# A two-layer encoder on one core: the second mixer's queries, weight sums and output scaling reordered

## Chip, cores and metric

The kernel runs on one NeuronCore of a Trainium2 chip. The metric is the device time of one execution in microseconds (us). Before the change three runs gave a median of 1949.46 us (1948.32 to 1952.08).

## What is computed

Two sequences (512 and 256 tokens, each with 16 learned tokens in front, so 528 and 272) go through two layers of width 1024, in float32. Layer 0 mixes with a bidirectional mLSTM, layer 1 with differential attention; each is followed by a SwiGLU block (FF = 2816). The change touches layer 1's mixer alone:

```python
def diff_attn(xn, w_in, g_q, g_k, ..., g_sub, w_out, lambda_init):
    proj = xn @ w_in
    q = proj[..., :D_QK_W].reshape(B, L, D_HEADS, 2, D_HD)          # 8 heads, 2 x 64
    k = proj[..., D_QK_W:2 * D_QK_W].reshape(B, L, D_HEADS, 2, D_HD)
    v = proj[..., 2 * D_QK_W:].reshape(B, L, D_HEADS, 2 * D_HD)
    q = partial_rope(_rms_f32(q, g_q), cos, sin) * (D_HD ** -0.5)
    k = partial_rope(_rms_f32(k, g_k), cos, sin)
    s = einsum("bhcqd,bhckd->bhcqk", q, k); p = softmax(s)
    a = p[:, :, 0] - lam * p[:, :, 1]
    o = _rms_f32(einsum("bhqk,bhkv->bhqv", a, v), g_sub) * (1.0 - lambda_init)
    return o.reshape(B, L, D_V_W) @ w_out
```

## The kernel before

Large products are made as seven smaller ones each (a Strassen-like scheme: sums of quarters of the weights times sums of quarters of the tokens), and each float32 factor is split in a high and a low part, so that TensorE makes three passes (high x high, high x low, low x high). In layer 1's mixer such a group of seven is called a **job**: `("kv", i)` gives the keys and the values of head i, `("q", i)` the queries of heads 2i and 2i+1. One product `(kind, i, j)`, j = 0 to 6, is 12 matmuls of 128x400 (`mix_product`, L1556); a half of it is 6. `MIX_ORDER` lists all 84 products in the order of TensorE: 14 first ones (`kv 0`, `q 0`), then what `made_in(hd)` puts beside the attention of head hd (three of head 0's go ahead of its attention, `N_AHEAD`).

For product number m:

- SyncE loads quarters of the weights into buffers (`mix_load`, L901): `raw` holds four, `mix_sums` and `mix_more` two each. A load waits until the buffer's last use is over.
- GpSimd adds quarters where a product needs a sum (`factor_sums`, L1118).
- The high part is made by ScalarE up to m = 20 (`mix_high`, L2850), by GpSimd after that (L1134); the low part always by GpSimd (L1138). There are four slots, so number m+4 waits for product m.
- ScalarE copies a finished product out of PSUM (`mix_copy`, L2863) or VectorE adds it to what is there (`mix_add`, L2040/L2042). Two PSUM banks are in turn; a product waits until its bank is read. Queries from `q 1` on are split: four of the seven products in one head (0, 3, 2, 1), three (5, 4, 6) in the next.

Beside this GpSimd issues accumulating DMAs from HBM to HBM, which make the weight sums of layer 1's SwiGLU (`add_for_sum`, L1090 to L1100, `in_sums`): one behind every third product from m = 12 on, 1280 or 1536 KB each.

The attention of a head (`head` in each engine's program) has six query tiles: `attn_scores` (TensorE, L1673/L1678), `maxima` (VectorE, L2496/L2498), `exps` (ScalarE, L3187), `combine` (VectorE, L2505 to L2510), `turn_attention` (TensorE, L1695), `turned` (ScalarE, L3193/L3194), `attend` (TensorE, L1705), `output` (VectorE, L2515), `squared` (ScalarE, L3200). Within head hd also the next head's queries and keys are rotated (`rope_start`, `rope_end`, L2453 to L2465) and squared (`squares_of`, L3146), their squares summed on TensorE (`square_sum`, L1595), roots taken (`key_query_roots`, L3159), inverted and spread (`invert_key_roots`, L2469/L2471), transposed (`turn_key_roots`, L1631) and multiplied into the keys (`normalise_k`, L2489/L2491). The head before is scaled by its own root (`scale_output`, VectorE, L2524) and transposed (`turn_output`, L1656). TensorE walks through 13 places of a head; `beside(place)` puts in the halves of products that `HALVES` gives to it. Every engine runs its list strictly in the order in which it is written.

Of the kernel before, what the change touches and what calls it, by code (L numbers as in the profile page):

```python
# [28 lines left out]
P = 128  # L29
# [152 lines left out]
KV_ORDER = (0, 3, 2, 1, 5, 4, 6)  # L182


def query_pair(hd):

    return hd // 2


def made_in(hd):  # L190

    i, steps = query_pair(hd + 2), [("kv", hd + 1, j) for j in KV_ORDER]
    if hd % 2 == 0 and hd + 3 < D_HEADS:
        return [*steps[0:6], ("q", i, 0), steps[6], ("q", i, 3), ("q", i, 2), ("q", i, 1)]
    if hd % 2:
        i = query_pair(hd + 1)
        return [*steps[0:6], ("q", i, 5), steps[6], ("q", i, 4), ("q", i, 6)]
    return steps
# [13 lines left out]
def split_query(kind, i):  # L212
    return kind == "q" and i > 0


def added(kind, i, j):

    return j in ((3, 5, 4, 6) if split_query(kind, i) else (3, 5, 4))
# [6 lines left out]
def mix_bank(kind, i, j):  # L225

    if kind == "kv":
        return 6 if j in (0, 2, 4, 6) else 7
    if i == 0:
        return 4 if j in (0, 2, 4, 6) else 5  # L230
    return 6 if j == 3 else 7


def mix_opens(kind, i, j):

    return j in ((0, 3, 5, 4) if split_query(kind, i) else (0, 3, 1))


def freed_by(kind, i, j):

    if split_query(kind, i):
        return {0: ("kv", 2 * i - 1, 5), 3: ("kv", 2 * i - 1, 6), 2: ("q", i, 0), 1: ("q", i, 2),
                5: ("kv", 2 * i, 5), 4: ("q", i, 5), 6: ("q", i, 4)}[j]
    if j in (2, 1, 5, 4, 6):
        return kind, i, {2: 0, 1: 3, 5: 1, 4: 2, 6: 4}[j]
    if kind == "q" or i == 0:
        return None
    if i == 1:
        return "kv", 0, {0: 6, 3: 5}[j]
    if i % 2 == 0:  # L250
        return "q", query_pair(i), {0: 3, 3: 1}[j]
    return {0: ("kv", i - 1, 6), 3: ("q", query_pair(i - 1), 6)}[j]
# [5 lines left out]
S_FIRST, S_SECOND, B_MORE, B_LAST = 4, 5, 6, 7  # L258


def factor_steps():
# [14 lines left out]
    steps = {**whole("kv", 0, 0, 2, B_MORE, B_LAST), **whole("q", 0, 1, 3, 0, 2)}  # L276
    a, b, c, e = 1, 3, 0, 2
    for i in range(1, D_HEADS):
        steps.update(whole("kv", i, a, b, c, e))
    for i in range(1, D_HEADS // 2):  # L280
        steps.update(whole("q", i, a, b, c, e))
        steps["q", i, 5] = (b, [(a, w00), (b, w01), (second, w10), (first, w11)],
                            [(a, a, second), (b, b, first), (b, b, a)])
# [3071 lines left out]
```

## Time and profile before

| | us |
|---|---|
| runs, median (3) | 1949.46 |
| profiled execution | 1946.94 |
| its span, first to last instruction | 1945.0 |
| TensorE matmul busy in the span | 1867.3 (96%) |
| VectorE / ScalarE / GpSimd busy | 1277.2 / 929.5 / 1323.1 |

The span is what the trace shows; the profiled execution's own time is 1.94 us longer. TensorE is busy nearly throughout, so time is lost where it idles and where its granted clock is halved. Positions are microseconds from the start of the span: the second mixer begins at about 911 and its last head ends at about 1390.

### The profile page before, as it was taken

The page shows a single profiled execution, that of the slowest core. Times are in us where ns is not written, and L with a number is a line of the kernel's source. Part 1 is how long each engine was busy: PE and PEld are TensorE (multiplying, and loading weights), DVE is VectorE, ACT ScalarE, POOL GpSimd, SP SyncE. Part 2 cuts the span into 40 slices and gives each one's busy share as a digit, 9 for nine tenths or more (in the row PEclk, how much of TensorE's full clock was granted, in tenths as well). Part 3 has the DMA queues.
Part 4 walks back from the last instruction along what each step waited for, and adds up shares of the span by engine and source line. Part 5 has one row for each costly group of instructions (what it writes and reads, how often), then busy time and mean ns, then how long its engine had stood idle before and what let it go on. Part 6 is the DMA issues. An engine that isn't in the chain of part 4 may idle for free. (4 is left out here: it accounts for less than half of the span.)

```text
span 1945.0 us, 31468 instructions
## 1 busy us (share of the span) xinstructions
PE 1867.3 (96%) x10741; PEld 1754.6 (90%) x10741; DVE 1277.2 (66%) x2120; ACT 929.5 (48%) x1997; POOL 1323.1 (68%) x1741
## 2 busy tenths in 40 slices
PE   9999999999999999998769999989999999999999
PEld 8888889999999999998748777777789999999998
DVE  6756657777576766578426667776577665757563
ACT  6544444454444454546325454545455454545453
POOL 4453453677778786886738788773349787878885
PEclk9999999999999999998869899998999999999999
DMA  7899997368797977843356676753424444353534
GB/s 258 270 235 242 226 247 213 108 151 220 198 275 201 272 198 251 235 125 125 91 103 143 117 153 122 149 104 67 126 75 133 119 125 136 111 146 103 154 113 130
DMA packets 389163, 319.43 MB, mean 164 GB/s; under 512 B 15196, under 2 KB 329343, under 8 KB 388759
## 3 DMA queue, kind: packets, MB, share of 16 engines
q1 hardware_dynamic: 358464, 247.51, 42.0%
q0 software_dynamic: 28416, 69.21, 19.9%
q8 instruction: 82, 1.34, 0.3%
q10 hardware_dynamic: 2134, 0.82, 0.2%
q14 instruction: 67, 0.54, 0.1%
HBM read 308.58 MB, written 147.32 MB: 234 GB/s over the span
## 5 line engine op out<-in xcount | busy, mean ns | idle before, releaser
L1308 PE MATMUL ps<-sx,wh 128*128 128x400 f32 (+1 forms) x2044 | 530.9, 341 | 0.9 <-POOL wl L1147 0.5
L1147 POOL TENSOR_TENSOR wl<-raw,wh 128x256 fp32r<-128x256 f32 (+1 forms) x432 | 354.8, 853 | 96.7 <-ACT wh L2702 95.3
L1308 PEld LDWEIGHTS ps<-sx,wh 128*128 128x128 f32 x2044 | 373.7, 188 | 3.1 <-ACT gt_first L2717 0.9
L1308 PE MATMUL ps<-sx,wl 128*128 128x400 f32 (+1 forms) x1022 | 348.0, 340 | 0.0
L1147 POOL TENSOR_TENSOR wl<-raws,wh 128x256 fp32r<-128x256 f32 x328 | 281.3, 902 | 91.9 <-ACT wh L2702 91.6
L1074 POOL CAST wh<-raw 128x256 fp32r<-128x256 f32 x156 | 65.5, 461 | 259.3 <-PE ps L1223 187.0
L1308 PE MATMUL ps<-fx,wh 128*128 128x400 f32 (+1 forms) x904 | 236.4, 343 | 3.7 <-POOL wl L1147 3.4
L2127 DVE TENSOR_TENSOR h<-h,ps 128x400 f32<-128x400 f32 (+1 forms) x280 | 154.0, 560 | 127.8 <-PE ps L1308 127.7
L1556 PE MATMUL ps<-sx,wh 128*128 128x400 f32 x672 | 209.4, 386 | 17.5 <-ACT q_sq L3146 5.4
L1308 PEld LDWEIGHTS ps<-sx,wl 128*128 128x128 f32 x1022 | 192.2, 188 | 0.0
L2702 ACT ACTIVATE wh<-raw 128x512 fp32r<-128x512 f32 (+2 forms) x268 | 142.3, 535 | 100.9 <-PE ps L1308 86.8
L2702 ACT ACTIVATE wh<-raws 128x512 fp32r<-128x512 f32 (+2 forms) x202 | 108.3, 537 | 157.4 <-PE ps L1308 149.9
L1308 PEld LDWEIGHTS ps<-fx,wh 128*128 128x128 f32 x904 | 165.1, 189 | 5.0 <-DVE h L2127 4.0
L1308 PE MATMUL ps<-fx,wl 128*128 128x400 f32 (+1 forms) x452 | 154.2, 341 | 0.0
L1556 PEld LDWEIGHTS ps<-sx,wh 128*128 128x128 f32 x672 | 129.0, 204 | 25.2 <-issue 6.8
L1308 PE MATMUL ps<-sx,w5h 128*128 128x400 f32 (+1 forms) x532 | 138.3, 341 | 0.3 <-ACT gt L2717 0.3
L1078 POOL TENSOR_TENSOR wl<-raw,wh 128x256 fp32r<-128x256 f32 x156 | 128.7, 854 | 3.2
L1556 PE MATMUL ps<-sx,wl 128*128 128x400 f32 x336 | 125.1, 372 | 0.0
L3187 ACT ACTIVATE wk<-ps,nb,qkr 128x528 f32<-128x528 f32 (+1 forms) x96 | 68.3, 716 | 105.8 <-DVE nb L2498 105.6
L1147 POOL TENSOR_TENSOR w5l<-raw,w5h 128x256 fp32r<-128x256 f32 x112 | 95.0, 870 | 24.9 <-ACT w5h L2702 24.7
L1223 PE MATMUL ps<-xh,wh 128*128 128x272 f32 (+2 forms) x384 | 102.5, 345 | 0.0
L1223 PE MATMUL ps<-xl,wh 128*128 128x272 f32 (+2 forms) x384 | 101.4, 342 | 0.0
(393 smaller groups left out, 4221.2 us busy)
## 6 DMA issues: line engine op xcount, KB each, us to landing
in_sums<-in_ffn_w_in_dram SPq DMA_DIRECT2D x16, 1536.0 KB, 10.6
raw<-in_sums SPq DMA_DIRECT2D x96, 256.0 KB, 3.1
in_sums<-in_ffn_w_in_dram SPq DMA_DIRECT2D x16, 1280.0 KB, 7.8
raw<-in_ffn_w_in_dram SPq DMA_DIRECT2D x80, 256.0 KB, 3.0
raws<-in_sums SPq DMA_DIRECT2D x80, 256.0 KB, 3.0
raw<-out_sums SPq DMA_DIRECT2D x120, 128.0 KB, 2.6
raws<-in_ffn_w_in_dram SPq DMA_DIRECT2D x52, 256.0 KB, 3.2
raw<-in_d_w_in_dram SPq DMA_DIRECT2D x52, 256.0 KB, 3.4
```

The costliest lines, as they stand in the source:

```text
L1074: ins = pool.tensor_copy(wh[:, slot, c], raw[:, slot, c])
L1078: ins = pool.tensor_tensor(wl[:, slot, c], raw[:, slot, c], wh[:, slot, c].bitcast(F32), ALU.subtract)
L1147: ins = pool.tensor_tensor(slot_of(n, 1)[:, c], raw_of(n)[:, c], slot_of(n, 0)[:, c].bitcast(F32), ALU.subtract)
L1223: mm = pe.matmul(out, w[:, slot, k * P:(k + 1) * P], x(k)[:, a:b], start=(k + q == 0), stop=(k == k_tiles - 1 and q == 2), skip_group_chec ...
L1308: mm = pe.matmul(product_bank(layer, s, j), slot_of(n, low_w)[:, k * P:(k + 1) * P], x, start=(j in OPENS and k + q == 0), stop=(k == tile ...
L1556: mm = pe.matmul(ps[:, mix_bank(kind, i, j), 0:HT], mix_weight(m, low_w)[:, p * P:(p + 1) * P], sx[0][:, p * NPROD + j, low_x, :], start=( ...
L2127: ve.tensor_tensor(part, part, product_bank(layer, s, j), ALU.add if result_of(s, j)[0] >= 4 else ALU.subtract).then_inc(out_read, 1)
L2702: sc.activation(slot_of(n, 0)[:, 0:columns], raw_of(n)[:, 0:columns], ACT.Copy).then_inc(prod_hi, 1)
L3187: sc.activation(prob(i, c)[:, 0:keys], scores_of(i)[:, c, :], ACT.Exp, bias=nb[:, i, c:c + 1], scale=qkr[:, odd, 2 * i + c:2 * i + c + 1], ...
```

## The change

1. **Whole query jobs in one stream.** `JOBS` lists the jobs (kv 1, q 1, kv 2, kv 3, q 2, ...), each with all seven products in a row; `PER_HEAD` cuts the stream for the heads. Head 0 gets 13 products instead of 11, head 5 gets 8 instead of 10. Jobs take turns in the two PSUM banks.
2. **Queries early.** VectorE rotates the next head's queries behind its first `combine`, not behind the third output. TensorE sums the queries' squares in place 6 and the keys' in place 7 (the other way round before), and the end of a head is ordered anew.
3. **ScalarE scales** the outputs of heads 0 to 5.
4. **First sums on VectorE.** The eight additions for `kv 0` and `q 0` go from GpSimd to VectorE (one instruction of 512 columns each). `q 0` gets two buffers of its own (`mix_early`).
5. **High parts:** ScalarE makes them up to m = 15 (`N_HIGH = 16`), and copies a product ahead of making the next high part.
6. **Later sums:** `add_for_sum` begins at m = 17.

```diff
-KV_ORDER = (0, 3, 2, 1, 5, 4, 6)
+JOBS = (("kv", 1), ("q", 1), ("kv", 2), ("kv", 3), ("q", 2), ("kv", 4), ("kv", 5), ("q", 3), ("kv", 6), ("kv", 7))
+PER_HEAD = (13, 10, 11, 10, 11, 8, 7)
...
-                if m >= N_FIRST + N_AHEAD + KP:
+                if m >= N_HIGH:
                     pool.wait_ge(mix_done, m - 3)
...
-                if m >= 12 and m % 3 == 0 and m // 3 - 4 < 4 * N_PART - 2:
-                    add_for_sum(1, m // 3 - 4)
+                if m >= N_FIRST + N_AHEAD and (m - N_FIRST - N_AHEAD) % 3 == 0 and (m - N_FIRST - N_AHEAD) // 3 < 4 * N_PART - 2:
+                    add_for_sum(1, (m - N_FIRST - N_AHEAD) // 3)
...
-                if not last:
-                    turn_key_roots(hd + 1, 0)
-                beside(9, (2, 4, 5))
-                if not last:
+                beside(9, (2, 4, 5))
+                if not last:
+                    turn_key_roots(hd + 1, 0)
+                    turn_attention(hd, 4, first)
+                    beside(11)
                     turn_key_roots(hd + 1, 1)
-                beside(10, (2, 5, 6))
-                turn_attention(hd, 4, first)
-                if not last:
+                    attend(hd, odd, 4)
                     attn_scores(hd + 1, even, 0)
...
+                rope_start(0, qx)
                 combine(hd, 1)
+                rope_end(0, qx, g)
...
+            weight_sums(4)
             mix_add(("kv", 0, 3))
             mix_add(("q", 0, 3))
+            weight_sums(6)
+            weight_sums(7, 6)
...
             for m in range(N_FIRST):
-                mix_high(m + 4)
                 if not added(*MIX_ORDER[m]):
                     mix_copy(MIX_ORDER[m])
+                if m + 4 < N_HIGH:
+                    mix_high(m + 4)
...
             first_roots(1)
-            for m in range(N_FIRST, N_FIRST + N_AHEAD):
-                mix_high(m + 4)
             sc.wait_ge(lam_sums, 2)
```

The order of the instructions at the three places that matter follows; in brackets stand the semaphores that an instruction waits for. First ScalarE just ahead of head 0's attention, before (`wh` high parts, `h`, `wk` queries and keys, `qk` roots, `lam` the scalar lambda, `nb` the negative maximum):

```order
L2850 ACTIVATE wh<-mix_sums 128x512 [waits gate_x,mix_done]
L3146 ACTIVATE q_sq<-h 128x768 [waits mix_added]
L2850 ACTIVATE wh<-mix_sums 128x512 [waits gate_x,mix_done]
L2863 ACTIVATE h<-ps 128x384 [waits mix_done]
L2863 ACTIVATE wk<-ps 128x400 [waits mix_done]
L3165 ACTIVATE qk<-ps 128x12 [waits qks_done]
L2850 ACTIVATE wh<-mix_sums 128x512 [waits gate_x,mix_done]
L2850 ACTIVATE wh<-raw 128x512 [waits gate_x,mix_raw_in0,mix_done]
L2850 ACTIVATE wh<-raw 128x512 [waits gate_x,mix_raw_in1,mix_done]
L3314 ACT_TABLE_LOAD
L3314 ACTIVATE lam<-lam 128x2 [waits lam_sums]
L3187 ACTIVATE wk,sums<-ps,nb,qkr 128x528 [waits nb_ready] x2
```

and after:

```order
L2885 ACTIVATE wh<-raw 128x512 [waits gate_x,mix_raw_in1,mix_done]
L3197 ACTIVATE qk<-ps 128x16 [waits qks_done]
L2885 ACTIVATE wh<-raw 128x512 [waits gate_x,mix_raw_in3,mix_done]
L3178 ACTIVATE q_sq<-h 128x768 [waits mix_added]
L2895 ACTIVATE h<-ps 128x384 [waits mix_done]
L2895 ACTIVATE wk<-ps 128x400 [waits mix_done]
L3197 ACTIVATE qk<-ps 128x12 [waits qks_done]
L3372 ACT_TABLE_LOAD
L3372 ACTIVATE lam<-lam 128x2 [waits lam_sums]
L3228 ACTIVATE wk,sums<-ps,nb,qkr 128x528 [waits nb_ready] x2
```

Five high parts (the L2850 rows of `mix_sums` and of `raw` numbers 0 and 1) are gone from the way to the first exponentials.

Next TensorE at the end of head 1, before (`key_roots` the spread inverse roots, L1695 `turn_attention` of tile 4, L1556 half a product):

```order
L1631 MATMUL ps<-cst,key_roots 128x128 [waits lt_ready]
L1631 MATMUL ps<-cst,key_roots 128x128 x3
L1556 MATMUL ps<-sx,wh 128x400 [waits mix_split,mix_added]
L1556 MATMUL ps<-sx,wh 128x400
L1556 MATMUL ps<-sx,wl 128x400
L1556 MATMUL ps<-sx,wh 128x400 x2
L1556 MATMUL ps<-sx,wl 128x400
L1631 MATMUL ps<-cst,key_roots 128x128 [waits kn_part]
L1631 MATMUL ps<-cst,key_roots 128x128
L1631 MATMUL ps<-cst,key_roots 128x16 x2
L1695 MATMUL ps<-cst,wk 128x128 [waits a_ready,o_ready]
L1695 MATMUL ps<-cst,wk 128x128
```

and after (L1616, L1680 and L1537 are the same lines in the changed file):

```order
L1616 MATMUL ps<-cst,key_roots 128x128 [waits lt_ready]
L1616 MATMUL ps<-cst,key_roots 128x128 x3
L1680 MATMUL ps<-cst,wk 128x128 [waits a_ready,o_ready]
L1680 MATMUL ps<-cst,wk 128x128
L1680 MATMUL ps<-cst,wk 16x128
L1537 MATMUL ps<-sx,wh 128x400 [waits mix_split,mix_copied]
L1537 MATMUL ps<-sx,wh 128x400
L1537 MATMUL ps<-sx,wl 128x400
L1537 MATMUL ps<-sx,wh 128x400 x2
L1537 MATMUL ps<-sx,wl 128x400
L1616 MATMUL ps<-cst,key_roots 128x128 [waits kn_part]
L1616 MATMUL ps<-cst,key_roots 128x128
```

The half product that lay between the two transposes of the roots lies ahead of the first one now (just above these rows), and `turn_attention` follows that first transpose directly.

Last VectorE at the end of head 1, before, up to the spread roots (the first five rows are the queries' rotation):

```order
L2456 TENSOR_TENSOR swapped<-swapped,sq 128x512 [waits vstep]
L2456 TENSOR_TENSOR swapped<-swapped,sq 128x256
L2463 TENSOR_TENSOR wk<-wk,cq 128x512 [waits qsq_ready]
L2463 TENSOR_TENSOR wk<-wk,cq 128x256
L2465 TENSOR_TENSOR wk<-wk,swapped 128x768 [waits vstep]
L2505 RECIPROCAL rsum<-sums 128x2 [waits probs_ready]
L2507 SCALAR_TENSOR_TENSOR ratio<-sums,lam,rsum 128x1 [waits vstep]
L2510 SCALAR_TENSOR_TENSOR wk<-wk,ratio 128x272 [waits vstep]
L2042 SCALAR_TENSOR_TENSOR wk<-ps,wk 128x128 [waits mix_copied,mix_done]
L2042 SCALAR_TENSOR_TENSOR wk<-ps,wk 128x256
L2469 RECIPROCAL qkr<-qk 128x16 [waits qk_root]
L2471 COPY key_roots<-qkr 128x1024 [waits vstep]
```

and after, from the inversion on (`rs` roots of the outputs, L2504 the output of tile 3):

```order
L2457 RECIPROCAL rs<-rs 128x6 [waits qk_root]
L2458 RECIPROCAL qkr<-qk 128x16
L2460 COPY key_roots<-qkr 128x1024 [waits vstep]
L2494 RECIPROCAL rsum<-sums 128x2 [waits probs_ready]
L2496 SCALAR_TENSOR_TENSOR ratio<-sums,lam,rsum 128x1 [waits vstep]
L2499 SCALAR_TENSOR_TENSOR wk<-wk,ratio 128x272 [waits vstep]
L2485 TENSOR_REDUCE mx<-ps 128x2 [waits sc_ready]
L2487 SCALAR_TENSOR_TENSOR nb<-mx,qkr 128x2 [waits vstep]
L2478 TENSOR_TENSOR kd<-ps,wk 64x16 [waits vstep,lt_turned]
L2480 TENSOR_TENSOR wk<-ps,wk 128x512 [waits vstep]
L2504 TENSOR_SCALAR wk<-ps,rsum 128x128 [waits o_done]
L2465 RECIPROCAL qkr<-qk 128x12 [waits qk_root]
```

The rotation of the queries is gone from the way to `key_roots`, which comes ahead of `combine`; the output of tile 3 stands behind the first product of roots and keys, as before.

## Rows read from the trace of the kernel before

**Rows 1.** Timeline, 900 to 1001 us: TensorE's first matmul behind each long wait.
```profile
929.33 1.01 PE L1556 MATMUL ps<-sx,wh 128*128 128x400 f32 x2 [2.67 <-ACT h L2863]
...
943.65 1.04 PE L1556 MATMUL ps<-sx,wh 128*128 128x400 f32 x2 [2.96 <-ACT v_raw L2863]
...
971.10 0.70 PE L1556 MATMUL ps<-sx,wh 128*128 128x400 f32 x1 [5.42 <-ACT q_sq L3146]
...
1000.72 0.64 PE L1678 MATMUL ps<-kd,h 128*128 128x32 f32 x2 [16.22 <-ACT wk L3187]
```

**Rows 2.** Timeline, 965 to 1000 us: what stands behind these waits.
```profile
966.64 1.40 POOL L1118 TENSOR_TENSOR mix_sums<-raw 128x256 f32<-128x256 f32 x2 [4.12 <-DMA raw<-in_d_w_in_dram]
...
969.68 0.63 ACT L2850 ACTIVATE wh<-mix_sums 128x512 fp32r<-128x512 f32 x1 [8.97 <-POOL mix_sums L1118]
...
980.25 1.24 POOL L1090 DMA_DIRECT2D in_sums<-in_ffn_w_in_dram  x1
...
994.52 0.63 ACT L2850 ACTIVATE wh<-raw 128x512 fp32r<-128x512 f32 x1 [12.74 <-DMA raw<-in_d_w_in_dram]
...
997.54 1.25 DVE L2496 TENSOR_REDUCE mx<-ps 128x2 f32<-128x1056 f32 x1
```

**Rows 3.** Stretches of 2 us: busy by engine, granted clock, DMA share, GB/s.
```profile
948.00:950.00 2.00, 2.00 (x9) 1.98 (x8) 1.97 (x4) 0.63 (x1) 2.00 (x3) 0.60 0.00 0
978.00:980.00 2.00, 2.00 (x8) 1.98 (x7) 0.40 (x2) 0.82 (x3) 1.81 (x4) 0.50 0.99 187
1010.00:1012.00 2.00, 1.58 (x8) 1.17 (x7) 0.55 (x1) 0.63 (x2) 0.94 (x3) 0.74 0.00 0
1098.00:1100.00 2.00, 2.00 (x9) 1.72 (x8) 1.54 (x4) 0.57 (x1) 0.00 (x0) 0.56 1.14 210
1346.00:1348.00 2.00, 2.00 (x11) 1.45 (x8) 1.33 (x3) 1.85 (x4) 0.00 (x0) 0.50 0.00 0
```

**Rows 4.** TensorE's waits, whole span: us in total, times, longest.
```profile
PE ps L1631 <- DVE key_roots L2471: 15.0, 6, 3.6
...
PE ps L1695 <- DVE wk L2515: 5.2, 7, 2.5
...
PE ps L1678 <- DVE wk L2491: 1.8, 6, 0.3
...
PE ps L1656 <- DVE wk L2524: 1.2, 2, 0.6
PE ps L1631 <- DVE wk L2491: 1.2, 2, 0.6
```

**Rows 5.** Timeline: TensorE's wait in head 1 and one in head 6.
```profile
1091.03 1.12 PE L1631 MATMUL ps<-cst,key_roots 128*128 128x128 f32 x4 [3.08 <-DVE key_roots L2471]
...
1331.05 0.77 PE L1695 MATMUL ps<-cst,wk 128*128 128x128 f32 x5 [2.48 <-DVE wk L2515]
```

**Rows 6.** Timeline: two-input additions on VectorE and GpSimd, alone and beside each other.
```profile
910.51 0.56 DVE L2012 TENSOR_TENSOR axe<-axo,axe 128x400 f32<-128x400 f32 x1
...
922.62 1.94 POOL L1118 TENSOR_TENSOR mix_sums<-mix_more 128x256 f32<-128x256 f32 x2
922.84 1.11 DVE L2016 SCALAR_TENSOR_TENSOR axo<-an,axo 128x400 f32<-128x400 f32 x1
```

**Rows 7.** Timeline, head 0: scaled copies on ScalarE and a high part on GpSimd.
```profile
1006.61 1.14 ACT L3179 ACTIVATE va<-ps,rt 128x128 f32<-128x128 f32 x4 [5.94 <-issue]
...
1010.98 0.74 POOL L1134 CAST wh<-raw 128x256 fp32r<-128x256 f32 x2 [14.35 <-PE ps L1556]
```

**Rows 8.** Timeline, end of head 2: roots, their spread, keys, output of tile 3.
```profile
1137.52 0.17 ACT L3159 ACTIVATE qk<-ps 128x28 f32<-128x28 f32 x1
...
1142.51 0.76 DVE L2471 COPY key_roots<-qkr 128x1024 f32<-128x1024 f32 x1
...
1144.91 0.69 DVE L2491 TENSOR_TENSOR wk<-ps,wk 128x512 f32<-128x512 f32 x1
...
1145.52 0.34 DVE L2515 TENSOR_SCALAR wk<-ps,rsum 128x128 f32<-128x128 f32 x1
```

More of the change, by code:

```diff
@@ L190, in made_in @@
 def made_in(hd):
[L192 to L198, printed above, removed]
+    start = sum(PER_HEAD[:hd])
+    return IN_JOBS[start:start + PER_HEAD[hd]]
 MIX_ORDER = [("kv", 0, 0), ("q", 0, 0), ("kv", 0, 3), ("q", 0, 3), *(("kv", 0, j) for j in (2, 1, 4, 5, 6)),
@@ L2663, in _ @@
             ve.wait_ge(attn_set, ATTN_SET)
[L2664 to L2665 removed]
+            for hd in range(D_HEADS - 1):
+                head(hd)
+            last_head(D_HEADS - 1, 1, 0)
             output(D_HEADS - 1, 1, NQ - 1)
@@ L3216, in head @@
                 odd, even, short = hd % 2, 1 - hd % 2, hd == D_HEADS - 2
-                steps = [] if last else made_in(hd)
-                before = [] if first else made_in(hd - 1)
-                def copy(kind, j, of):
-                    for x in of:
-                        if not added(*x) and x[0] == kind and x[2] == j:
-                            mix_copy(x)
+                g, i = hd + 1, query_pair(hd + 1)
+                full = not odd and not short
                 if not first:
                     turned(hd - 1, 5)
-                    copy("q", 1, before)
+                if short or last:
+                    mix_copy(("kv", hd, 6))
                 if last:
-                    copy("kv", 6, before)
                     for k in (2, 3):
@@ L3234, in head @@
                 exps(hd, odd, 1)
+                if odd and not last:
+                    mix_copy(("q", i, 6))
+                elif short:
+                    mix_copy(("kv", g, 0))
+                elif full:
+                    mix_copy(("kv", g, 2))
                 if not first:
-                    copy("kv", 0, steps)
                     squared(hd - 1, even, 5)
                     values(hd, odd, 0)
+                if odd and not last:
+                    mix_copy(("kv", g, 0))
                 if last:
@@ L3262, in head @@
                 turned(hd, 2)
[L3263 to L3269 removed]
+                if full:
+                    mix_copy(("q", i + 1, 2))
                 exps(hd, odd, 4)
                 squared(hd, odd, 2)
+                if odd and g + 1 < D_HEADS - 1:
+                    mix_copy(("kv", g, 6))
+                elif full:
+                    mix_copy(("q", i + 1, 1))
                 if not first:
@@ L3275, in head @@
                 if not last:
-                    key_query_roots(hd + 1)
+                    key_query_roots(g)
                 turned(hd, 3)
                 exps(hd, odd, 5)
+                if odd and g + 1 < D_HEADS - 1:
+                    mix_copy(("kv", g + 1, 0))
                 squared(hd, odd, 3)
-                copy("q", 2, steps)
+                if not first and not last:
+                    scale_output(hd - 1, even)
                 if short:
```

346 lines of the change are left out of this document (196 added, 150 removed).

## The prediction

> **What bounds the kernel now.** I read the page first: the span is 1945.0 us, and TensorE's matmuls fill 96% of it, so an edit can only win where TensorE idles or runs at half clock. The table of busy slices dips in one place, between 900 and 1030 us, where layer 0 hands over to layer 1's mixer. There the timeline shows four long waits of TensorE, of 2.67, 2.96, 5.42 and 16.22 us [rows 1]; the reader should take the last figure in each line as time lost ahead of that instruction. Then the same timeline for the engine named as releaser, one step back each time [rows 2]. The longest chain is plain: ScalarE sat 12.74 us at a high part whose weights were still in a DMA, and only afterwards, behind a table load, came the exponentials of head 0's first tile. That high part feeds a product far behind. It is simply ahead of the exponentials in ScalarE's list. The DMA was late because an accumulating transfer had been issued at 980.25, just before it. The two waits before are of the same sort: ahead of the wait of 5.42 us ScalarE stood 8.97 us at a high part whose weight sums GpSimd made late (it waited 4.12 us for a load), and the squares of the queries, which TensorE needed, stood behind it; ahead of the 2.96 us it was a copy.
>
> Next the granted clock in stretches of 2 us [rows 3]. After such a wait TensorE runs at 0.50, 1.2 GHz instead of 2.4: from 943.7 to about 949.2, from 971.1 to 980.3, from 1000.7 to 1011.0, and in head 1 from 1091.0 to 1098.9. The rows show the last slice of each of these, partly or wholly at half clock. Half of such a stretch is lost, if matmuls fill it.
>
> Last the sums of waits in the heads [rows 4]: six times TensorE waited for the spread key roots, 15.0 us in all, and the small waits at a head's end add 1.8 + 1.2 + 1.2 us and of the 5.2 us about 1.4 (3.5 of it, among them the 2.48 us of [rows 5], lie elsewhere).
>
> **The handover, up to head 0's first scores.** ScalarE now copies before it makes a high part, `q 0` no longer waits for buffers that `kv 0` holds, the sums come from VectorE, and no high part beyond m = 15 is in the way. So the waits of 2.96 and 5.42 us go, and with them the half clock behind: 949.2 − 943.7 = 5.5 and 980.3 − 971.1 = 9.2 us, half of it 2.8 and 4.6. Together 15.8 us. What takes the place of the covered work? The first wait, 2.67 us, stays, since VectorE begins its sums only when the token norms are done. Its two sums in a row are 512 columns of two SBUF inputs; a row shows 0.56 us for 400 columns, so 0.72 each. ScalarE's high part follows, where before it came after its six parameter DMAs. I charge 0.5 us, with bounds of a gain of 1 (GpSimd no longer adds beside VectorE's last token steps) and a loss of 2.8.
>
> Here a rule speaks against the change. The rows first: one such VectorE instruction that ran beside a GpSimd addition took 1.11 instead of 0.56 us, and two GpSimd pieces took 1.94 instead of 1.40 [rows 6, 2]. The Trainium skill, page "SBUF — State Buffer", section "Who interferes with whom", says that a VectorE instruction with two SBUF inputs contends with a GpSimd instruction that reads SBUF, and the later one blocks. By it all eight additions would double while GpSimd makes low parts; the trace agrees at 922 us. The sum would then lose 2 x 0.71 = 1.4 us in place of 0.5, since only the first two additions have TensorE waiting; the other six are made two or more products ahead. I keep 0.5.
>
> Net: 15.8 − 0.5 = **15.3 us**.
>
> **The first exponentials.** Of the 16.22 us what remains is a chain that no edit touches: VectorE's maximum starts at 997.54 and TensorE resumes at 1000.72 [rows 2, 1], 3.2 us, and I add 0.1 for the signal ahead of it. The weights' late load now stops GpSimd, several products ahead, and not ScalarE. Gain 16.2 − 3.3 = **12.9 us**. Half clock follows still, but as behind the 2.96 us wait: 5.5 us instead of 10.3, half of the difference, **2.4 us**.
>
> GpSimd pays with five high parts, 0.74 us a pair of pieces [rows 7]; in the trace it idled 14.35 us just there, so they are hidden. If that cover goes (the stall that made it is the one removed), it has the 3.3 us of the new wait and the attention between the products; a product then needs 0.74 + 1.4 us and its share of sums, against 2.2 us of matmuls. Kv 1's loads are now all in ahead of the first accumulating transfer, which comes at m = 17. The first that collide with it are `q 1`'s, needed some 20 us later. I charge **1.0 us** for them, between 0 and the 12.74 us that a late one cost before.
>
> **The ends of the heads.** The six waits for key roots go, 15.0 us. In head 2 the roots were there at 1137.7, but the spread ended at 1143.27 [rows 8], behind the queries' rotation and a `combine`. Without these it could end 2 us behind the roots, and TensorE comes half a product (6 matmuls, 1.1 us) later. In odd heads the keys' rotation stands there instead, but it runs while the keys' squares are still summed. With the waits goes half clock in heads 1, 3 and 5: 3.9 us from 1091.03 to 1098.9 [rows 3, 5] and, from slices not shown of about 3.2 us each, 1.6 in each of the others. And the small waits, 5.6.
>
> New waits come. First, `turn_attention` of tile 4 needs the output of tile 3, which on VectorE stands behind the first product of roots and keys, and this needs the transpose just ahead on TensorE. The half product that covered it is gone. From the start of that product to the end of the output it is 1145.52 + 0.34 − 1144.91 = 0.95 us [rows 8]; with a small product ahead of it and the signals I take 1.3 us, in seven heads: 9.1. Second, ScalarE's six scaled copies, 1.14 / 4 = 0.28 us each [rows 7], 1.7 us, lie ahead of the copies that `attend` of tile 4 waits for; a half product and a transpose hide most, 0.5 us in six heads: 3.0. Third, the next head's first scores stand later, so that only about 2.3 us of TensorE's work cover a chain of 3.3 us as above, plus a little for the output ahead of it: 1.2 us in seven heads: 8.4. Sum 20.5.
>
> Net: 15.0 + 3.9 + 3.2 + 5.6 − 20.5 = **7.2 us**. Bounds: −6, if each new wait is half as long again and half clock stays, and +15, if the third is hidden.
>
> What else changes costs nothing that I can see: an added reciprocal on VectorE (against six scalings that leave), the same 84 products, and two products moved from head 5 to head 0.
>
> **The sum.** 15.3 + 12.9 + 2.4 + 7.2 − 1.0 = 36.8 us. The profiled execution took 1946.94 us; 1946.94 − 36.8 = 1910.1. The median of the runs is 2.5 us above that execution, which I leave as spread. Against no change, 0.2% (3.9 us) is about what the measurement can tell.
>
> **Rivals.**
> - *The heads give nothing back.* Their new waits weigh as much as the old ones, at the −6 bound: 36.8 − 13 = 24 us, **1923 us**. For: the new order is tight, three waits in 9 us. Against: 15.0 us of old waits have one cause that is clearly removed. Chance 0.16.
> - *Loads take ScalarE's place as the bound.* `q 1`'s weights come late, and TensorE waits in head 0 for GpSimd, up to 12 us with 5 of half clock behind: 36.8 + 1 − 17 = 21 us, **1926 us**. For: the load behind the transfer of 980.25 took that long. Against: GpSimd is three products ahead, and head 0's attention lies between. Chance 0.07.
> - *Slower: half clock at each head's end.* In head 6 the wait of 2.48 us [rows 5] was followed by half clock until about 1349 [rows 3], some 17 us, 8.5 lost. If the new waits, 3.0 us in 9, do this in every one of seven heads, 60 us are lost: 1910 + 60 = **1970 us**. It decides from the fifth such head on (36.8 / 8.5 = 4.3). For: waits of 2.5 us did it. Against: head 2 had 2.0 us of waits in small pieces behind a 1.40 us one at full clock. Chance 0.04.
> - *More:* the third wait is hidden and head 0's own short waits go too: **1902 us**. Chance 0.12.
> - *No effect,* because another wait ahead of the first scores binds: 0.01.
>
> The forecast has 0.60. Range 1901 to 1925: it takes in the first rival and the better case and leaves out the slow end and half of the second rival. Faster by over 0.2%: 0.95; within: 0.01; slower: 0.04.
>
> **What would show it.** Right: TensorE's wait ahead of head 0's second scores 3 to 4 us; no wait over 1 us between 930 and it; the spread key roots gone from the list of waits; new waits of about 1.3 us at `turn_attention` behind the output and of about 1 us at the next head's scores; head 0 starting about 28 us earlier. Wrong: GpSimd's low part as a releaser of long waits in head 0, or granted clock under 1.00 at every head's end.

## The result and the profile after

The changed kernel takes 1920.76 us (median of four runs, 1917.30 to 1924.38) against 1948.89 us before (1943.67 to 1952.08): a ratio of 0.9865, 95% interval 0.9844 to 0.9887. The forecast was 1910 us in 1901 to 1925. The profiled execution, the fastest of the four, took 1917.30 us with a span of 1915.5, so 29.5 us of span are gone between the two traces where 36.8 had been added up; between the medians it is 28.1 us.

The list of TensorE's waits in the changed kernel (us in total, times, longest) begins like this:

```profile
PE ps L1680 <- DVE wk L2504: 13.5, 8, 3.3
PE ps L1663 <- ACT wk L3228: 12.9, 8, 4.6
PE ps L1690 <- ACT h L3235: 6.4, 13, 1.3
PE ps L1537 <- issue: 5.4, 2, 3.4
...
PE ps L1537 <- DVE h L2114: 3.0, 1, 3.0
```

The spread key roots, 15.0 us in [rows 4], are no longer in it. What replaced them stands in the first three lines: `turn_attention` behind an output, scores behind exponentials, `attend` behind ScalarE's copies.

Three marks cut the way into pieces: the mixer's first matmul, head 0's first scores, head 7's second scores. TensorE's rows before, at the three marks, at a long wait that [rows 1] leaves out (916.47), and at head 1's second scores (1050.13):

```profile
911.61 0.53 PE L1556 MATMUL ps<-sx,wh 128*128 128x400 f32 x2
...
916.47 1.01 PE L1556 MATMUL ps<-sx,wh 128*128 128x400 f32 x2 [3.06 <-DVE h L2127]
...
983.14 0.30 PE L1678 MATMUL ps<-kd,h 128*128 128x32 f32 x2
...
1050.13 0.41 PE L1678 MATMUL ps<-kd,h 128*128 128x32 f32 x2
...
1357.46 0.41 PE L1678 MATMUL ps<-kd,wk 128*128 128x32 f32 x2
```

and after, with the long waits up to head 0 (the counterparts of [rows 1]) and one in head 6:

```profile
910.66 0.53 PE L1537 MATMUL ps<-sx,wh 128*128 128x400 f32 x2
...
915.51 0.60 PE L1537 MATMUL ps<-sx,wh 128*128 128x400 f32 x2 [3.04 <-DVE h L2114]
...
921.16 0.60 PE L1537 MATMUL ps<-sx,wh 128*128 128x400 f32 x2 [2.04 <-issue]
...
928.60 1.01 PE L1537 MATMUL ps<-sx,wh 128*128 128x400 f32 x2 [3.38 <-issue]
...
967.73 0.60 PE L1537 MATMUL ps<-sx,wh 128*128 128x400 f32 x2 [0.49 <-POOL wl L1118]
...
969.99 0.30 PE L1663 MATMUL ps<-kd,h 128*128 128x32 f32 x2
...
975.97 0.64 PE L1663 MATMUL ps<-kd,h 128*128 128x32 f32 x2 [4.62 <-ACT wk L3228]
...
986.26 1.04 PE L1537 MATMUL ps<-sx,wh 128*128 128x400 f32 x2 [3.22 <-ACT wk L2895]
...
1031.72 0.41 PE L1663 MATMUL ps<-kd,h 128*128 128x32 f32 x2 [1.62 <-ACT wk L3228]
...
1300.92 0.77 PE L1680 MATMUL ps<-cst,wk 128*128 128x128 f32 x5 [2.48 <-DVE wk L2504]
...
1326.51 0.41 PE L1663 MATMUL ps<-kd,wk 128*128 128x32 f32 x2 [1.12 <-ACT wk L3228]
```

| stretch | before | after | gained | forecast |
|---|---|---|---|---|
| up to the mixer's first matmul | 911.61 | 910.66 | 0.95 | 0 |
| first matmul to head 0's first scores | 71.53 | 59.33 | 12.2 | 15.3 |
| wait ahead of head 0's second scores | 16.22 | 4.62 | 11.6 | 12.9 |
| from there to head 7's second scores | 356.74 | 350.54 | 6.2 | 2.4 + 7.2 − 1.0 = 8.6 |
| the rest | 587.54 | 588.99 | −1.45 | 0 |

The gains add up to 29.5. Four causes of the 7.3 us that are missing can be read off; together they weigh more than that, since half clock also went in two places that the sum had not counted.

**A small VectorE instruction blocked by GpSimd.** In the timeline of the changed kernel, VectorE and GpSimd at head 0's first maximum:

```profile
971.40 1.26 DVE L2485 TENSOR_REDUCE mx<-ps 128x2 f32<-128x1056 f32 x1 [3.11 <-PE ps L1658]
972.69 1.54 DVE L2487 SCALAR_TENSOR_TENSOR nb<-mx,qkr 128x2 f32<-128x2 f32 x1
...
972.02 1.85 POOL L1098 TENSOR_TENSOR mix_sums<-mix_sums,raw 128x256 f32<-128x256 f32 x2
```

The product of maximum and root, 128x2, takes 0.16 us at most other places and 1.54 here, while GpSimd adds weight quarters. The difference, 1.38 us, is the whole distance between the wait of 4.62 us and a chain of 3.24; 3.3 had been forecast.

**ScalarE's order in head 0.** Its rows behind head 0's second scores:

```profile
983.12 1.14 ACT L3211 ACTIVATE va<-ps,rt 128x128 f32<-128x128 f32 x4 [7.20 <-issue]
984.14 0.81 ACT L3228 ACTIVATE wk<-ps,nb,qkr 128x528 f32<-128x528 f32 x1
...
985.68 0.53 ACT L2895 ACTIVATE wk<-ps 128x400 f32<-128x400 f32 x1
```

ScalarE is idle for 7.20 us ahead of values that TensorE turns only at 982.44. The copy of product `kv 1, 2`, finished since 970, stands behind these values and behind exponentials. TensorE's next product needs the bank of that copy and waits 3.22 us.

**Half clock.** In slices of 2 us (PE busy, ..., granted clock, DMA share, GB/s) of the changed kernel:

```profile
942.00:944.00 2.00, 2.00 (x8) 2.00 (x7) 0.00 (x0) 0.00 (x0) 0.00 (x0) 0.50 0.01 4
978.00:980.00 2.00, 2.00 (x6) 1.44 (x5) 1.30 (x2) 0.00 (x0) 1.92 (x5) 0.50 1.10 211
988.00:990.00 2.00, 2.00 (x9) 1.73 (x9) 0.00 (x0) 0.48 (x2) 0.48 (x1) 0.50 1.02 193
1308.00:1310.00 2.00, 2.00 (x11) 1.99 (x11) 0.35 (x1) 1.36 (x5) 0.00 (x0) 0.56 0.92 281
1328.00:1330.00 2.00, 2.00 (x9) 1.15 (x6) 1.03 (x1) 1.08 (x2) 0.00 (x0) 0.50 1.13 207
```

TensorE runs at 1.2 GHz behind both waits of head 0 (976 to 982.3, 986.3 to 992.2), behind three head ends (1033 to 1037, 1268.5 to 1273, 1326.5 to 1331.7), and from 940.85 to 944.5. There it had not waited at all.

In two places half clock shrank or went though no edit touches the wait ahead of it. The mixer's second product waits 3.06 us before and 3.04 after; two matmuls behind it take 1.01 us before, at half clock until 922.3, and 0.60 after, at full clock. With that TensorE reaches the third product earlier and waits there, 2.04 us at 921.16. In the kernel below with the addition behind the maximum, whose edit comes into play later, it is the other way round again: half clock from 914.8 to 921.6 and no wait at the third product. In head 6 a wait of 2.48 us behind an output stands in both traces ([rows 5] and 1300.92); half clock follows it for 17 us before and for 6.8 after (1303 to 1309.8). The kernel with head 0's copy early, which changes nothing there, has 13.7 us behind the same wait. So these two gains, 2.9 and 4.8 us, are luck of the execution, and the new wait takes 2.04 of the first back.

**The first sums.** ScalarE and VectorE at the wait of 928.60, in the changed kernel:

```profile
925.60 0.51 ACT L2895 ACTIVATE wk<-ps 128x400 f32<-128x400 f32 x1 [1.80 <-PE ps L1537]
926.32 0.63 ACT L2885 ACTIVATE wh<-mix_sums 128x512 fp32r<-128x512 f32 x1 [0.21 <-DVE mix_sums L2665]
...
925.53 0.69 DVE L2665 TENSOR_TENSOR mix_sums<-mix_sums,raw 128x512 f32<-128x512 f32 x1
```

TensorE had stopped at 925.22. ScalarE's high part needs VectorE's second sum, which ends at 926.22; the copy that is now ahead of it ends at 926.11, and begins when ScalarE has issued its six parameter transfers (925.56; they were not left behind, as the prediction had it). So the high part begins 1.10 us behind TensorE's stop, where it was 0.36 before (927.02 against 926.66). This is the 0.7 us by which 3.38 exceeds 2.67 [rows 1]; sum and copy bind within 0.1 us of each other, and no run parts them. The clock stays at 1.2 GHz behind it until about 934.1, 5.5 us, where it was 3.2 us before.

### The profile page after: what moved, and what is told of

Its sections match the earlier page's. It is cut to its first block and busy times, and to the rows that moved or that the text cites. A ratio compares the mean times of both kernels' runs of the same rounds, so it can differ in the third digit from the quotient of the medians.

```text
span 1915.5 us, 31447 instructions
## 1 busy us (share of the span) xinstructions
PE 1851.5 (97%) x10741; PEld 1743.8 (91%) x10741; DVE 1273.4 (66%) x2089; ACT 937.7 (49%) x2028; POOL 1315.5 (69%) x1729
## 5 line engine op out<-in xcount | busy, mean ns | idle before, releaser
L1537 PE MATMUL ps<-sx,wh 128*128 128x400 f32 x672 | 202.2, 376 | 12.3 <-issue 5.4
L1537 PEld LDWEIGHTS ps<-sx,wh 128*128 128x128 f32 x672 | 124.9, 198 | 19.2 <-issue 11.5
L1537 PE MATMUL ps<-sx,wl 128*128 128x400 f32 x336 | 122.5, 365 | 0.0
```

What stands on the lines that cost most here:

```text
L1537: mm = pe.matmul(ps[:, mix_bank(kind, i, j), 0:HT], mix_weight(m, low_w)[:, p * P:(p + 1) * P], sx[0][:, p * NPROD + j, low_x, :], start=( ...
```

## The experiments

Twelve kernels ran. Where a comparison is with the changed kernel, medians of different chips are a few us apart (the kernel before: 1943.69 to 1948.89), so the ratio to the kernel before is given and the trace is read at the place of the edit.

| kernel | median us | ratio to before | 95% interval |
|---|---|---|---|
| the changed kernel | 1920.76 | 0.9865 | 0.9844 to 0.9887 |
| before, three high parts to GpSimd | 1930.87 | 0.9937 | 0.9917 to 0.9957 |
| before, later sums | 1968.09 | 1.0120 | 1.0089 to 1.0152 |
| changed, early sums | 1920.70 | 0.9876 | 0.9843 to 0.9910 |
| changed, first sums on GpSimd | 1924.19 | 0.9893 | 0.9861 to 0.9925 |
| changed, scaling on VectorE | 1943.62 | 0.9982 | 0.9957 to 1.0007 |
| changed, head 0's copy early | 1917.46 | 0.9858 | 0.9825 to 0.9890 |
| changed, addition behind the maximum | 1922.02 | 0.9892 | 0.9851 to 0.9933 |
| changed, output 3 first | 1920.80 | 0.9887 | 0.9843 to 0.9930 |
| the same, scaling behind copies | 1913.82 | 0.9843 | 0.9809 to 0.9876 |
| changed, next scores first | 1932.81 | 0.9932 | 0.9907 to 0.9956 |
| all five edits | 1914.09 | 0.9819 | 0.9792 to 0.9846 |
| best: without two of them | 1905.52 | 0.9798 | 0.9780 to 0.9816 |

### Before, with three high parts moved to GpSimd

```diff
-                if m >= N_FIRST + N_AHEAD + KP:
+                if m >= N_FIRST + KP:
...
-            for m in range(N_FIRST, N_FIRST + N_AHEAD):
-                mix_high(m + 4)
```

> The kernel before, with one part of the change alone: ScalarE makes high parts up to m = 17 and GpSimd the three behind (18 to 20). The sums stay early (m = 12, 15, 18). Theory (the three high parts ahead of the first exponentials cost the 16.22 us): TensorE's wait ahead of head 0's second scores falls to 3.2 to 5 us and the half clock behind it is shorter; 11 to 15 us faster than before, about 1934 to 1938. Rival (the late load binds wherever its high part is made): the wait falls as well, but 8 to 12 us come back in head 0 behind GpSimd's low part; within 4 us of before.

TensorE's waits:

```profile
970.59 0.70 PE L1556 MATMUL ps<-sx,wh 128*128 128x400 f32 x1 [5.63 <-ACT q_sq L3146]
987.01 0.63 PE L1678 MATMUL ps<-kd,h 128*128 128x32 f32 x2 [3.25 <-ACT wk L3187]
```

The wait of 16.22 us is 3.25 us, with the sums as early as before, and 12.85 us of the median are gone (the kernel before took 1943.72 on that chip). The place of the high parts in ScalarE's list was the cause. The wait of 5.63 us ahead of it stays, so that one belongs to other parts of the change.

How the wait reached TensorE is not told in the prediction. Its first scores were through by 984.5, but VectorE's maximum began only at 997.54 [rows 2]. Ahead of it in VectorE's list stands an instruction on `lam`, which ScalarE makes behind the high parts and the table load:

```profile
996.77 0.16 DVE L1986 TENSOR_TENSOR lam<-lam 128x1 f32<-128x1 f32 x1 [18.00 <-ACT lam L3314]
```

So two lists in order held TensorE, one behind the other.

### Before, with the later sums

```diff
-                if m >= 12 and m % 3 == 0 and m // 3 - 4 < 4 * N_PART - 2:
-                    add_for_sum(1, m // 3 - 4)
+                if m >= N_FIRST + N_AHEAD and (m - N_FIRST - N_AHEAD) % 3 == 0 and (m - N_FIRST - N_AHEAD) // 3 < 4 * N_PART - 2:
+                    add_for_sum(1, (m - N_FIRST - N_AHEAD) // 3)
```

> The kernel before, with another part alone: the accumulating transfers for layer 1's SwiGLU begin at m = 17 instead of m = 12. Theory (the place of the high parts decides, the early sums only lengthen it): ScalarE still waits for the weights of a high part ahead of the exponentials, but for a load alone; TensorE's wait is 8 to 10 us instead of 16.22, 6 to 9 us faster than before. Rival 1 (the early sums alone made the wait): 3.2 to 5 us of wait, 11 to 15 us faster. Rival 2 (the load is late for other reasons): 14 to 17 us of wait, within 3 us of before.

TensorE's list of waits:

```profile
PE ps L1556 <- POOL wl L1138: 36.1, 3, 14.0
PE ps L1678 <- ACT wk L3187: 10.4, 2, 10.1
```

and GpSimd's timeline ahead of the first of the new waits:

```profile
1045.32 1.25 POOL L1094 DMA_DIRECT2D in_sums<-in_sums  x1
...
1059.63 4.04 POOL L1118 TENSOR_TENSOR raw<-raw,mix_sums 128x256 f32<-128x256 f32 x4 [10.82 <-DMA raw<-in_d_w_in_dram]
```

The first exponentials went about as the theory had it, 10.1 us. So the accumulating transfer issued at 980.25, which the prediction names as the reason for the late load, made some 6 of the 16.22 us; the rest stays without it. The time did not follow: 1.2% slower, outside all three expectations. One accumulating transfer in three products now starts in the place where heads 1, 3 and 5 load four quarters for one query product. These loads land only about when the transfer is through: in the list of transfers from 1040 to 1070 us it takes 13.0 us, two loads of 256 KB a median of 10.8 and five others 2.9. GpSimd waits 10 to 12 us in each of the three heads, and TensorE 36.1 us in three waits.

### Changed, with the early sums

The same two statements the other way round.

> The changed kernel with the sums at m = 12, 15, 18 again. Theory (a late load stops GpSimd several products ahead, so it costs little): the wait ahead of head 0's second scores stays 3 to 5 us, head 0 waits up to 5 us for GpSimd's low part; 0 to 5 us slower than the changed kernel. Rival (the later sums are needed): 8 to 15 us slower, long waits behind low parts between 960 and 1010 us.

It takes the same time. The wait ahead of head 0's second scores is 3.48 us (VectorE's product of maximum and root takes 0.40 us there). One wait of the kind just seen appears, in head 2:

```profile
1104.28 1.00 PE L1537 MATMUL ps<-sx,wh 128*128 128x400 f32 x2 [5.40 <-POOL wl L1118]
```

So in the new order of the jobs part 6 is worth nothing that can be measured: 1.1 us less of a wait ahead of head 0 against 5.4 us more in head 2, of 1920 us.

### Changed, with the first sums on GpSimd

```diff
-                    if N_FIRST <= n < N_MIX and FACTOR[MIX_ORDER[n]][2] and sums_before(n) == m:
+                    if n < N_MIX and FACTOR[MIX_ORDER[n]][2] and sums_before(n) == m:
...
-            weight_sums(4)
```

The other `weight_sums` calls go as well.

> The changed kernel with the eight first sums on GpSimd again. Theory (what VectorE's sums bring is that GpSimd's low parts are not behind sums): TensorE waits for low parts or for high parts behind sums between 925 and 965 us again, 2 to 6 us of them, 2 to 8 us slower than the changed kernel with the half clock behind. Rival (ScalarE's order alone took the handover's waits away): no new wait over 0.5 us there, within 1.5 us in the stretch.

The rival's numbers hold. Head 0's first scores start at 969.50 (969.99 in the changed kernel), the waits are 0.58, 3.93 and 0.49 us at the places of 2.04, 3.38 and 0.49. The waits of 2.96 and 5.42 us do not come back, so VectorE's sums are not what took them away. Nor do they cost anything in sum: on GpSimd the sums are ready earlier (925.3) but ScalarE comes later. By the ratios this kernel is some 5 us slower than the changed one, but the intervals overlap, and nothing of it shows in this stretch.

Which of the rest took the waits away (ScalarE's copies first, GpSimd's high parts from m = 16, the two buffers for `q 0`) was not tried apart. The traces suggest an answer. Ahead of the 2.96 us before, the copy that TensorE needed stood on ScalarE behind a high part that waited 7.32 us for GpSimd's sum (942.57); in this kernel ScalarE still waits 4.14 us for such a sum (940.05), but the copy is ahead of it (935.40). And the high part behind which the queries' squares stood, ahead of the 5.42 us [rows 2], is number 16, which ScalarE no longer makes.

### Changed, with the scaling on VectorE

```diff
                 normalise_k(g, even, kx, 1)
+                if hd:
+                    for t in range(NQ):
+                        ins = ve.tensor_scalar(on(even, t), on(even, t), rs[:, t:t + 1], None, ALU.mult)
+                        if t + 1 in (O_PART[0][1], NQ):
+                            ins.then_inc(os_ready, 1)
...
-                if not first and not last:
-                    scale_output(hd - 1, even)
```

> The changed kernel with the outputs scaled by VectorE again, behind the second product of roots and keys. Theory (ScalarE's scaling costs the 0.5 to 0.8 us waits at attend of tile 4, and on VectorE its six instructions of some 0.3 us would lie ahead of the next head's first maximum): the waits at attend of tile 4 go, those at the next head's second scores grow by 1.5 to 2 us in heads 1 to 6; 5 to 9 us slower. Rival (VectorE has room there): within 2 us, or faster by 3.

It costs far more: hardly anything of the gain is left. This profiled execution took 1953.81 us, 10 above the median of its ten runs (1931.37 to 1954.88), so it shows the cost at its largest. VectorE's row in head 1 and TensorE's wait behind ScalarE's delivery in head 3:

```profile
1076.52 3.68 DVE L2609 TENSOR_SCALAR wk<-wk,rs 128x128 f32<-128x128 f32 x6
...
1192.75 0.41 PE L1641 MATMUL ps<-cst,wk 128*128 128x128 f32 x2 [3.89 <-ACT h L3252]
```

The six scalings take 3.68 us here, ahead of `combine` 5, and 1.3 to 4.4 in the six heads (ScalarE: 1.86): a single one takes 0.28 us in half of the cases and up to 2.34 beside GpSimd's additions. All that follows is late, and the second half of the turned output waits for ScalarE's delivery, 12.4 us in six waits, which neither theory nor rival had. The other part is half clock. The stretches from 1030 to 1280 and from 1280 to 1400 us in this kernel, then in the changed one, which is further on in its heads by then:

```profile
1030.00:1280.00 250.00, 226.15 (x1335) 193.59 (x1334) 171.54 (x323) 115.94 (x331) 177.88 (x261) 0.94 0.64 123
1280.00:1400.00 120.00, 101.32 (x528) 81.36 (x528) 68.93 (x141) 56.00 (x153) 41.37 (x61) 0.82 0.42 91
```

```profile
1030.00:1280.00 250.00, 228.94 (x1428) 197.63 (x1428) 174.03 (x328) 135.32 (x389) 198.42 (x282) 0.99 0.69 131
1280.00:1400.00 120.00, 109.29 (x652) 92.17 (x651) 69.53 (x143) 59.44 (x154) 48.85 (x78) 0.96 0.40 99
```

The missing share of clock times the PE busy time is 226 x 0.06 + 101 x 0.18 = 32 us against 229 x 0.01 + 109 x 0.04 = 7 us. It stands at the heads' ends (1085 to 1091.5, 1139.5 to 1146.5, 1194 to 1201 and 1249 to 1255.5, among others). This is the mechanism of the prediction's slower rival: it decides here, and did not in the changed kernel. Another place for the scalings in VectorE's list was not tried.

### Changed, with head 0's copy early

```diff
                 if first:
+                    mix_copy(("kv", g, 2))
                     values(hd, odd, 0)
...
-                elif full:
+                elif full and not first:
                     mix_copy(("kv", g, 2))
```

> The changed kernel; in head 0 ScalarE copies product kv 1, 2 ahead of the values and of the second tile's exponentials, not behind them. Theory (the 3.22 us wait of TensorE at 986.26 is ScalarE's order: the copy stands behind values that come from TensorE itself): that wait goes, and the half clock behind it (986.3 to 992.2, 2.9 us lost) too; 4 to 6 us faster than the changed kernel. Rival (TensorE then waits for the second tile's exponentials instead): 0 to 2 us.

The wait is 0.59 us, the granted clock from 970 to 1030 us 0.96 instead of 0.89, and from head 0's second scores to head 1's it is 51.76 us instead of 55.75: 4.0 us, as the theory had it. Not all of it is the copy's: in the trace of the next kernel, where the copy stands as in the changed one and the wait is 3.22 us again, full clock follows that wait and the same distance is 53.21 us. In this profiled execution heads 1 to 6 lost it again, at a lower clock; the medians can't tell the two kernels apart.

### Changed, with GpSimd's addition behind the maximum

```diff
             def mix_parts(m):
+                if m == N_FIRST + N_AHEAD + 1:
+                    pool.wait_ge(nb_ready, 1)
```

> The changed kernel; GpSimd waits for head 0's first negative maximum before it adds weight quarters for the products from m = 18 on. Theory (VectorE's small product of maximum and root, 128x2, took 1.54 instead of 0.16 us since GpSimd added beside it): it takes 0.16 to 0.3 us and TensorE's wait ahead of the second scores is 3.2 to 3.4 us instead of 4.62; 1 to 2 us faster, in the trace. Rival (it waited for something else): still about 1.5 us and 4.6 us.

VectorE and TensorE at that place:

```profile
970.19 0.16 DVE L2489 SCALAR_TENSOR_TENSOR nb<-mx,qkr 128x2 f32<-128x2 f32 x1
...
972.09 0.41 PE L1665 MATMUL ps<-kd,h 128*128 128x32 f32 x2 [3.24 <-ACT wk L3230]
```

0.16 and 3.24 us, as the theory had it. 1.4 us is below what the total can show.

### Changed, with the output of tile 3 first, and with the scaling moved too

```diff
-                normalise_k(g, even, kx, 0)
                 output(hd, odd, 3)
+                normalise_k(g, even, kx, 0)
```

> The changed kernel; VectorE writes the output of tile 3 ahead of the first product of roots and keys. Theory (turn_attention of tile 4 waits for that output, but attend of tile 4 waits for ScalarE's copies behind six scaled copies, which then binds): the seven waits of 1.25 us at turn_attention fall to 0.2 to 0.4, those at attend of tile 4 grow by about 0.9 each; 0 to 2 us faster. Rival (each wait stands by itself): 6 to 8 us faster.

In head 1 the wait at `turn_attention` is gone and the one at `attend` of tile 4 has grown from 0.83 to 1.75 us:

```profile
1072.65 0.94 PE L1690 MATMUL ps<-va,h 128*128 128x128 f32 x6 [1.75 <-ACT h L3235]
```

The same time as the changed kernel, but not because every wait has come back. `turn_attention` falls from 13.5 to 4.5 us in all, `attend` grows from 6.4 to 8.7, and 2.1 us at the key roots of head 5 are new: about half of what went. The clock took the rest in this execution, 0.96 and 0.91 in the two stretches above against 0.99 and 0.96. The next kernel adds, on ScalarE:

```diff
-                if not first and not last:
-                    scale_output(hd - 1, even)
                 if short:
                     split_y(1)
                 turned(hd, 4)
+                if not first and not last:
+                    scale_output(hd - 1, even)
```

> As the one before, and ScalarE scales the outputs of the last head behind the copies for attend of tile 4, not ahead of them. Theory (the scaled copies are what attend waits for): both waits go, 1.0 us at turn_attention in seven heads and 0.5 to 0.8 us at attend in five; 7 to 10 us faster than the changed kernel. Rival (the next head's scores, behind their exponentials, take it all back): their seven waits grow from 1.0 to 2 us, 0 to 3 us faster.

Now both are gone but for 2.41 us at `turn_attention` in head 5 and 1.0 us in other heads. The next heads' scores take a part back, as the rival said (11.8 us in seven waits where it was 8.25), yet this kernel is 7.0 us below the one without the second edit, on the same chip. In head 2 these rows are left, with no wait at `attend` of tile 4 between them and 1.51 us at the scores where it was 1.02:

```profile
1120.71 0.55 PE L1680 MATMUL ps<-cst,wk 128*128 128x128 f32 x3 [0.30 <-DVE wk L2504]
1128.81 0.41 PE L1663 MATMUL ps<-kd,wk 128*128 128x32 f32 x2 [1.51 <-ACT wk L3228]
```

### Changed, with the next head's scores first

```diff
-                    attend(hd, odd, 4)
                     attn_scores(hd + 1, even, 0)
+                    attend(hd, odd, 4)
...
-                output(hd, odd, 4)
                 maxima(g, even, 0)
+                output(hd, odd, 4)
```

> The changed kernel; at a head's end TensorE makes the next head's first scores ahead of attend of tile 4, and VectorE takes their maximum ahead of the output of tile 4. Theory (the wait ahead of the next head's second scores is the part of the chain of maximum and exponentials that TensorE's work does not cover): these seven waits fall from 1.0 to 1.6 us to 0.5 us or less; 3 to 5 us faster than the changed kernel. Rival (the scores then wait for the second product of roots and keys instead): about 0.9 us of new waits in each head, 0 to 1 us.

Both expectations fail: 12 us slower than the changed kernel. The scores wait for the second product of roots and keys, as the rival said, and a third wait that neither had comes in: ScalarE delivers the first half of the turned output behind the squares of output 4, which is later now, and TensorE's second half waits for that. The waits they aimed at did fall, from 8.25 to 5.7 us, and those at `attend` from 6.4 to 2.5. The list of waits:

```profile
PE ps L1641 <- ACT h L3247: 8.3, 6, 2.6
PE ps L1663 <- DVE wk L2480: 5.6, 7, 0.8
```

### All edits together, and without two of them

Head 0's copy, GpSimd's addition, output 3 with the scaling, the next scores, and one more on ScalarE: for m = 0 and 1 the high part ahead of the copy.

> The changed kernel with five edits at once: head 0's early copy, GpSimd's addition behind the first negative maximum, the output of tile 3 ahead of the keys with ScalarE's scaling behind the copies for attend, the next head's scores and maximum earlier, and ScalarE's first two high parts ahead of its first two copies. Theory (the waits are separate): 3.4 to 4.0 us (copy) + 1.4 + 7 + 3 to 5 + 0.7, so 15 to 18 us faster than the changed kernel, about 1903 to 1906. Rival (where one wait goes the next binds, above all the next head's exponentials): 8 to 11 us faster, about 1910 to 1913. The first wait behind ScalarE's high part falls from 3.38 to 2.7 us if the copy ahead of it was the cause, and stays if VectorE's sums were.

1914.09 us, about as the rival had it: the scores wait 0.81 us in every head and the turned output up to 2.41 us, as in the kernel with the next scores first. On the first wait it is inconclusive: it was 3.10 us, but ScalarE had still been issuing its parameter transfers until 928.5, later than elsewhere. Then without the scores first and without that last edit:

> The five edits without those two that did not help: head 0's early copy, GpSimd's addition behind the first negative maximum, and at the heads' ends the output of tile 3 ahead of the keys with ScalarE's scaling behind the copies for attend. Theory (these take away separate waits): 7 us from the heads' ends, 3 to 4 from the copy, 1.4 from the addition, 10 to 13 us faster than the changed kernel, about 1908 to 1911. Rival (half clock behind the waits that stay takes a part back): 6 to 8 us faster, about 1913.

1905.52 us: 38 us faster than the kernel before the change on the same chip. Against the changed kernel it is 15 us by the medians and 13 us by the ratios, at or above the upper end of the theory, and the intervals lie apart. From 1030 to 1280 us TensorE is busy for 235.96 us at a clock of 0.99, against 228.94 above.

## Why the prediction held, and where its sum was off

**Mechanism.** Right. The largest single wait was shown by an edit of its own: ScalarE's high parts ahead of the first exponentials (12.9 forecast for the wait, 11.6 measured; 12.85 us of the median with that part alone). The handover, as large a term, rests on the traces: one edit showed that its waits did not go because of VectorE's sums, and the rest was not tried apart.

**The handover, 15.3 forecast, 12.2 measured.** The waits of 2.96 and 5.42 us went, and no wait over 1 us stands between 930 us and head 0's first scores, as forecast. Mis-sized were two terms. The 2.8 us of half clock behind the wait of 2.96 did not go whole: 3.6 us at half clock stand at the same place with no wait ahead. And the first wait, charged with 0.5, grew by 0.7 for the reason given, but the half clock behind it, 5.5 us instead of 3.2, was not in the sum, nor was a new wait of 0.49 us behind GpSimd's low part. Left out altogether was the wait of 3.06 us at the mixer's second product, longer than the first of the four in [rows 1]: the half clock behind it went by luck (2.9 us), and a wait of 2.04 us came in its place.

The rule that the prediction set against its 0.5 us did not come to bear on the first two sums: GpSimd was idle beside them, and they took 0.68 and 0.69 us. A later sum took 1.14 us beside a low part, without TensorE waiting. At another place it cost time: the product of maximum and root took 1.54 us against 0.16, and 0.16 again once GpSimd waited. The Trainium skill, page "SBUF — State Buffer", section "Who interferes with whom", says that a VectorE instruction with two SBUF inputs contends with a GpSimd instruction that reads SBUF. The traces agree, with these numbers.

**The first exponentials.** The chain of 3.3 us was right (3.24 and 3.25 us in two kernels); the instruction blocked by GpSimd added 1.38, so the wait missed the 3 to 4 us that were to show the prediction right.

**Head 0 and the loads.** That the half clock behind the exponentials shrinks from 10.3 to 5.5 us was nearly right (6.3). The step that failed is that nothing else waits in head 0: two more products there made ScalarE's copy late, 3.22 us and another 5.9 us at half clock. The loads, charged with 1.0, cost nothing (early sums: no difference).

**The heads' ends.** From head 0's second scores to head 7's the gain is 6.2 us where 8.6 were forecast, and that is nearer than the working deserves. Two products, 4.4 us of matmuls, went from head 5 to head 0. Without them, head 0 (from its second scores to head 1's, 49.41 us before and 55.75 after) lost 1.9 us where 1.4 were to be gained, and the rest (307.33 and 294.79) gained 8.1 where 7.2 were forecast. Of the 8.1, 4.8 are the half clock in head 6 that went by luck. So the ends themselves gave about 3.3 of 7.2, half-way to the first rival, whose heads give nothing back.

The new waits, 20.5 forecast, are 11.05 (`turn_attention`: six of 1.25 to 1.43, one of 3.34), 3.87 (`attend` of tile 4) and 8.25 (next scores), together 23.2. The 3.34 us are in head 5, which lost two products and with them cover; its rows show VectorE's product of maximum and root at 0.86 us beside GpSimd's additions, but this was not tried apart. The bound of −6 does not come out of its own conditions either: half of 20.5 and the 7.1 us of half clock taken from 7.2 make −10, and the first rival 1927 us.

**Rivals.** "Slower by half clock" got 0.04. It did not happen (three of seven head ends), but with the scaling on VectorE the same order of work gives nearly the whole gain back by it. The sum had ScalarE's scaling at a loss of 3.0 us at `attend` and counted what VectorE is spared as nothing. The loss was 3.87; what is spared is what the new order rests on, since without it, with the scalings at the place that was tried, the kernel is some 23 us slower.

## What to carry to other kernels

An engine that runs its list in order makes every instruction behind a late one late: look for the earliest needed instruction that stands behind one needed later, and move that. A wait that is taken away at a tight place can come back as the next wait and as half clock (output 3 alone: nothing; with the scaling moved: 7 us), so follow the chain through all engines before pricing one edit. Work moved off an engine for the sake of order can be worth more than its own time: six scalings of 1.3 to 4.4 us a head on VectorE cost some 23 us, most of it as half clock. And before a gain is put down to an edit, look whether the clock changed behind a wait that the edit does not touch.

## What the runs showed of the hardware

- Half clock without a wait: 28 matmuls of two columns for the token norms, and directly behind them the clock is 0.50. So it is in ten of the eleven kernels in which no wait follows these matmuls (not in the one with the addition behind the maximum):

```profile
937.83 3.09 PE L1559 MATMUL ps<-ones,rstd 128*128 128x2 f32 x28
940.85 0.83 PE L1537 MATMUL ps<-sx,wh 128*128 128x400 f32 x2
```

- Half clock behind one and the same wait differs between executions: behind the 2.48 us in head 6 it lasts 6.8, 13.7 or 17 us, and behind the 3.22 us in head 0 it comes in seven of the eight kernels that have this wait.
- Loads of 256 KB that are issued beside an accumulating transfer of 1.25 to 1.5 MB from HBM to HBM land about when that ends (10.8 us against 2.9), and what this costs depends on which product's loads it meets: in waits of over 5 us of TensorE 36.1 us in the old order of the jobs with the later sums, 5.4 in the new one with the early sums.
- A VectorE instruction of two elements per partition can be held 1.4 us by a GpSimd addition. On a chain that nothing covers it is worth a wait on GpSimd's side.
